# Attention without a common meeting of engines, an earlier convolution, and fillers ahead of a block's first values

**Profiler page.** The page is one execution under the profiler, slowest core; times in us unless marked ns, Lnnn a source line. Parts: engine busy times, 40 slices in busy tenths (PEclk is TensorE's granted clock), DMA queues, the critical chain, the costliest instruction groups (busy, mean ns, idle before and its releaser), DMA issues.

```text
span 2016.4 us, 47253 instructions; the slowest of 8 cores (1992.5 to 2016.4 us)
## 1 busy us (share of the span) xinstructions
PE 1640.9 (81%) x16553; PEld 844.1 (42%) x16774; DVE 1113.5 (55%) x1973; ACT 1453.6 (72%) x1727; POOL 387.2 (19%) x329
## 2 busy tenths in 40 slices
PE   1586775887778778898999988998988999996985
PEld 1464553555444434443334433433433333342432
DVE  2667666344555624456664446766354667454853
ACT  1787766667978887777888868888876888782520
POOL 2255655103633302100000110000111000011220
PEclk9876787789888877888999989999998999998997
DMA  9934421299677603521224531222543222344555
GB/s 213 226 111 147 156 82 45 41 154 134 121 154 167 189 12 124 170 81 53 64 62 119 178 115 62 70 60 57 162 132 116 59 64 69 101 140 143 167 173 188
DMA packets 134198, 235.83 MB, mean 117 GB/s; under 512 B 18576, under 2 KB 75696, under 8 KB 132948
## 3 DMA queue, kind: packets, MB, share of 16 engines
q1 hardware_dynamic: 113668, 186.08, 30.4%
q0 software_dynamic: 20304, 46.71, 12.4%
HBM read 236.41 MB, written 34.09 MB: 134 GB/s over the span
## 4 chain that ended last, share of the span: by engine, by line
PE 54%; DVE 15%; ACT 9%; issue 9%; DMA 7%; POOL 3%; SPq 2%; DVEq 1%; POOLq 0%; ACTq 0%
PE ps L1121 13%; PE ps L1108 13%; PE ps L1348 13%; PE ps L1364 5%; ACT arena L2108 5%; DMA arena<-x_rot 3%; PE ps L1306 2%; DMA arena<-w_ada_p 2%; ACT arena L2003 1%; DMA arena<-wdn_s 1%; PE ps L1165 1%; DVE arena L1888 1%; POOL arena L701 1%; DVE arena L1424 1%; DVE arena L1890 1%
## 5 line engine op out<-in xcount | busy, mean ns | idle before, releaser
L2108 ACT ACTIVATE arena<-ps 128x1024 bf16<-128x1024 f32 x1024 | 1030.3, 1027 | 256.2 <-PE ps L1108 214.8
L1108 PE MATMUL ps<-arena 64*128 64x512 bf16 x2048 | 429.4, 414 | 66.0 <-ACT arena L2108 63.7
L1121 PE MATMUL ps<-arena 128*128 128x65 bf16 x8192 | 455.7, 201 | 26.1 <-DVE arena L1612 19.4
L1121 PEld LDWEIGHTS ps<-arena 128*128 128x128 bf16 x8192 | 327.3, 101 | 287.1 <-issue 286.6
L1348 PE MATMUL ps<-arena 128*128 128x512 bf16 x1302 | 354.8, 387 | 43.7 <-DVE arena L1890 20.2
L1108 PEld LDWEIGHTS ps<-arena 64*128 64x128 bf16 x2048 | 103.4, 94 | 391.8 <-issue 373.8
L1364 PE MATMUL ps<-arena 128*128 128x512 bf16 x653 | 183.1, 393 | 25.0 <-DMA arena<-wdn_s 15.5
L933 POOL DMA_DIRECT2D x_s<-arena x17 | 9.9, 580 | 952.4 <-DVE arena L1822 952.4
L1348 PEld LDWEIGHTS ps<-arena 128*128 128x128 bf16 x1408 | 114.4, 99 | 125.9 <-issue 50.7
L1888 DVE SCALAR_TENSOR_TENSOR arena<-ps,arena 128x511 f32<-128x511 f32 x176 | 131.6, 748 | 20.2 <-ACT arena L2242 5.5
L1890 DVE SCALAR_TENSOR_TENSOR arena<-ps,arena 128x510 f32<-128x510 f32 x176 | 131.7, 749 | 19.4 <-DVE arena L1888 1.4
(11 more groups left out here) (146 smaller groups left out, 1896.5 us busy)
## 6 DMA issues: line engine op xcount, KB each, us to landing
arena<-wup_s SPq DMA_DIRECT2D x220, 256.0 KB, 2.7
arena<-wdn_s SPq DMA_DIRECT2D x176, 256.0 KB, 3.5
arena<-x_rot SPq DMA_DIRECT2D x32, 1024.0 KB, 11.1
wup_s<-w_up_p POOLq DMA_DIRECT2D x4, 2816.0 KB, 29.6
arena<-w_dn_p SPq DMA_DIRECT2D x22, 512.0 KB, 4.9
arena<-w_ada_p POOLq DMA_DIRECT2D x8, 1024.0 KB, 10.8
arena<-x_rot SPq DMA_DIRECT2D x16, 512.0 KB
x_s<-arena POOLq DMA_DIRECT2D x16, 512.0 KB, 5.0
```

Of the source, the lines that this page charges most:

```text
L1108: mm = e.matmul(ps[:, 2 * (G % 2) + kv, :], lhsT=kT[hp, kt * 128:(kt + 1) * 128], rhs=qT[hp, qb, :], start=True, stop=True)
L1121: mm = e.matmul(ps[:, 4 + kv, j * 65:(j + 1) * 65], lhsT=P[G % NP][:, kv, j * 128:(j + 1) * 128], rhs=Vx[:, kt, kv, :], start=(kt == 0 and ...
L2108: e.activation(out=P[G % NP], in_=ps[:, 2 * (G % 2):2 * (G % 2) + 2, :], func=AF.Exp, scale=0.125).then_inc(S("exp_rdy"), 1)
```

**Old kernel.**

| what | us |
|---|---|
| median of 3 runs (lowest, highest) | 2026.41 (2014.14, 2074.78) |
| profiled execution, its own time | 2017.98 |
| span of its slowest core | 2016.4 |
| PE busy in the span | 1640.9 (81%) |
| ACT busy | 1453.6 (72%) |
| DVE busy | 1113.5 (55%) |
| POOL busy | 387.2 (19%) |

**Reference program.**

```python
u = adaln_modulate(x, shift1, scale1)
q, k, v, glu = jnp.split(u @ w_in, split_cols, axis=-1)
q, k = apply_axial_rope(rms_norm(q)), apply_axial_rope(rms_norm(k))
attn = rms_norm(gqa_attention(q, k, v))          # 8 heads, 2 kv heads, width 64
a, g = jnp.split(glu, 2, axis=-1)
h = depthwise_conv(a * sigmoid(g))               # width 31, 512 channels
h = silu(layer_norm(h)) @ w_pw2
h = rms_norm(h)
x = layer_norm(ALPHA * x + gate1 * (concat([attn, h]) @ w_o))
u = adaln_modulate(x, shift2, scale2)
val, gt = jnp.split(depthwise_conv(u @ w_up), 2, axis=-1)   # width 3
x = layer_norm(ALPHA * x + gate2 * ((gelu(gt) * val) @ w_down))
```

**Change tried.** The table of the first 256 items is rearranged: mini values at items 14 to 21, the mini norm at 22, adaLN products from 25 every 6 items, convolution chunks from 26 every 42, and the convolution's norm (`zn`) one phase at a time between the tanh calls. `stage_end` is gone: an engine waits only for the others it needs, GpSimd issues its first two adaLN weight loads ahead of its drain, and the waits for the shuffled convolution input move from GpSimd to SyncE. At the first item of a query block the fillers stand between the scores and the values.

```diff
-        put(20 + i, "V", 0, i)
-        put(28 + i, "V", 1, i)
-    put(14, "Sx", 0)
-    put(16, "Sx", 1)
-    put(33, "norm")
+        put(14 + i, "V", 0, i)
+        put(18 + i, "V", 1, i)
+    put(9, "Sx", 0)
+    put(12, "Sx", 1)
+    put(22, "norm")
...
-    for h, s in enumerate(range(27, 83, 7)):
-        put(s, "M", h)
-        put(s + 1, "Mx", h)
+    for h in range(8):
+        put(25 + 6 * h, "M", h)
+        put(26 + 6 * h, "Mx", h)
     for c in range(5):
-        b = 36 + 40 * c if c < 4 else 196
+        b = 26 + 42 * c if c < 4 else 200
...
-            stats, rs, zn, th = b + 32, b + 35, b + 36, b + 38
-            zT, gap, r2, cT = b + 42, 5, b + 64, b + 70
+            stats, rs, zn, th, zT, gap, r2, cT = b + 32, b + 35, b + 36, b + 38, b + 45, 5, b + 68, b + 72
...
-        put(zn, "zn", c)
         for t in range(conv_nt(c)):
-            put(th + t, "th", c, t)
-            put(th + t + 1, "z", c, t)
+            put(zn + 2 * t, "zn", c, t)
+            put(th + 2 * t, "th", c, t)
+            put(th + 2 * t + 2, "z", c, t)
...
-        def stage_end(e, me, k):
-            e.drain().then_inc(S("stage_" + me), 1)
-            for other in ENGS:
-                if other != me:
-                    e.wait_ge(S("stage_" + other), k)
+        def stage_wait(e, others):
+            for other in others:
+                e.wait_ge(S("stage_" + other), 1)
...
# SyncE
-            stage_end(e, "sp", 1)
+            stage_wait(e, ("pe", "dve", "act", "pool"))
             e.dma_start(out=ws, in_=ws_d).then_inc(S("ws_in"), 16)
+            e.dma_start(out=cbc, in_=cbc_d).then_inc(S("cbc_in"), 16)
             e.dma_start(out=gbc, in_=badag_d).then_inc(S("badag_in"), 16)
+            (waits for the shuffled convolution input)
# GpSimd
-            (waits for the shuffled convolution input)
-            stage_end(e, "pool", 1)
+            e.wait_ge(S("xn_a"), NRM[NPOS - 1])
             load_wl(0)
             load_wl(1)
+            e.drain().then_inc(S("stage_pool"), 1)
+            stage_wait(e, ("pe", "dve", "act"))
# TensorE, items 256 to 1023 (items 64, 128 and 192 likewise)
-                att(256 + s)
+                ahead(256 + s)
+                if s % NKT:
+                    values(256 + s)
                 while done < PLAN[s]:
                     filler(done)
                     done += 1
+                if s % NKT == 0:
+                    values(256 + s)
# VectorE
-            stage_end(e, "dve", 1)
+            e.drain().then_inc(S("stage_dve"), 1)
+            stage_wait(e, ("pe", "act", "pool"))
```

More of the change, by code:

```diff
@@ L92, in first_quarter @@
         put(7 + i, "S", 1, i)
-        put(20 + i, "V", 0, i)
-        put(28 + i, "V", 1, i)
-    put(14, "Sx", 0)
-    put(16, "Sx", 1)
-    put(33, "norm")
[L98 to L101, removed]
-    for h, s in enumerate(range(27, 83, 7)):
-        put(s, "M", h)
-        put(s + 1, "Mx", h)
+        put(14 + i, "V", 0, i)
[3 more added lines that the diff above has]
+    put(22, "norm")
+    put(26, "rs")
+    put(28, "mout")
+    put(34, "W")
+    put(35, "Wx")
+    for h in range(8):
+        put(25 + 6 * h, "M", h)
+        put(26 + 6 * h, "Mx", h)
     for c in range(5):
-        b = 36 + 40 * c if c < 4 else 196
+        b = 26 + 42 * c if c < 4 else 200
         if c < 4:
@@ L118, in first_quarter @@
                 put(b + 4 * j + 3, "Ax", c, j)
-            stats, rs, zn, th = b + 16, b + 19, b + 20, b + 27
-            zT, gap, r2, cT = b + 42, 4, b + 51, b + 54
+            stats, rs, zn, th, zT, gap, r2, cT = b + 16, b + 19, b + 20, b + 26, b + 34, 5, b + 45, b + 48
         put(stats, "st", c)
         put(rs, "crs", c)
-        put(zn, "zn", c)
         for t in range(conv_nt(c)):
-            put(th + t, "th", c, t)
-            put(th + t + 1, "z", c, t)
+            put(zn + 2 * t, "zn", c, t)
+            put(th + 2 * t, "th", c, t)
+            put(th + 2 * t + 2, "z", c, t)
             put(zT + gap * t, "zT", c, t)
             put(zT + gap * t + 1, "zTx", c, t)
[L129 to L133, removed]
+            put(zT + gap * t + 3, "pw", c, t)
+            put(zT + gap * t + 4, "hp", c, t)
+            put(cT + 3 * t, "cT", c, t)
+            put(cT + 3 * t + 1, "cTx", c, t)
         put(r2, "r2", c)
@@ L746, in prog_sp @@
                     shuffle(e, *k)
-            stage_end(e, "sp", 1)
+            stage_wait(e, ("pe", "dve", "act", "pool"))
             e.dma_start(out=ws, in_=ws_d).then_inc(S("ws_in"), 16)
+            e.dma_start(out=cbc, in_=cbc_d).then_inc(S("cbc_in"), 16)
             e.dma_start(out=gbc, in_=badag_d).then_inc(S("badag_in"), 16)
-            e.dma_start(out=cbc, in_=cbc_d).then_inc(S("cbc_in"), 16)
+            for b in range(2):
+                e.wait_ge(S(f"h_mv{b}"), HMV[NGP][b])
+            for v in G_SP:
+                e.wait_ge(S(f"h_sp{v}"), 256)
+            e.wait_ge(S("hx_mv"), 16 * 32)
             for i in range(30):
@@ L1109, in qk, with ahead, values @@
                 mm.then_inc(S("pe_qk"), 1)
-            def att(G):
-                qb, kt = divmod(G, NKT)
+            def ahead(G):
                 if G + 2 < NITEM:
                     qk(G + 2)
+            def values(G):
+                qb, kt = divmod(G, NKT)
                 if kt == 0:
@@ L1273, in prog_pe @@
             for s in range(256):
-                att(s)
-                next(first)
+                ahead(s)
+                if s > 0 and s % NKT == 0:
+                    next(first)
+                    values(s)
+                else:
+                    values(s)
+                    next(first)
             def wo_aT(w, t):
@@ L1658, in conv_stats, with conv_zn @@
                 e.wait_ge(S("cv_mv"), c + 1)
[L1660 to L1664, removed]
+            def conv_zn(c, t):
+                n, q = conv_rows(c), conv_qs(c)[t]
+                if t == 0:
+                    e.wait_ge(S("cv_rs"), c + 1)
+                mine(e.scalar_tensor_tensor(out=hc[:n, q, :], in0=hc[:n, q, :], scalar=cmv[:n, q, 0:1], in1=cbc[:n, 0, :], op0=ALU.subtract, op1=ALU.mult))
                 wait_mine()
-                for q in conv_qs(c):
-                    e.scalar_tensor_tensor(out=hc[:n, q, :], in0=hc[:n, q, :], scalar=crs[:n, q:q + 1], in1=cbc[:n, 1, :], op0=ALU.mult, op1=ALU.add).then_inc(S("cv_b"), 1)
-                e.wait_ge(S("cv_b"), conv_base(c) + conv_nt(c))
+                e.scalar_tensor_tensor(out=hc[:n, q, :], in0=hc[:n, q, :], scalar=crs[:n, q:q + 1], in1=cbc[:n, 1, :], op0=ALU.mult, op1=ALU.add).then_inc(S("cv_b"), 1)
+                e.wait_ge(S("cv_b"), conv_base(c) + t + 1)
             def conv_z(c, t):
@@ L1770, in job_first @@
                         conv_stats(c)
-                    for (c,) in pieces("zn", s):
-                        conv_zn(c)
+                    for c, t in pieces("zn", s):
+                        conv_zn(c, t)
                     for c, t in pieces("z", s):
```

**Effect.** Run time stayed within half a per cent, down by 0.47%.

The changed kernel takes 2006.99 us (median of 16 runs); the kernel before, run beside it, 2024.76 us. The ratio, from which disturbed runs are left out (the medians have some), is 0.9953, 95% interval 0.9935 to 0.9971. That is about 9.5 us of 2018. The profiled execution took 2006.78 us, against 2017.98 us before.

A forecast was written before the change was run, and what follows sets the result against it. TensorE and ScalarE were taken to pace each other, an exponential of about 1.03 us per attention item, so only waits stopping one count. Gains of 4, 6 and 4 us sum to 14 of 2018; predicted 2010 us, range 1988 to 2032.

The forecast's parts named there:

- the first: Start of attention: TensorE's wait for the adaLN weight load goes, a wait for the mini norm's bank comes; gain 4 us.
- the third term: First values of a block after 750 us: fillers put ahead shorten the 15.4 us wait for VectorE; gain 4 us.
- the second: Norm by phase: ScalarE's tanh waits of 5.7 + 1.1 us for the four-phase norm nearly all go; gain 6 us.
- the prediction's own two waits: Start of attention: TensorE's stand for weights, about 411 to 416.6, goes; its wait for the bank, near 404 to 410, comes.
- The way to the other side: Early attention: GpSimd's later drain releases VectorE late, ScalarE and TensorE stall 10 to 15 us more, clock falls; near 2038 us.
- the rest and TensorE's granted clock: Outside the three gains: the rest, TensorE's granted clock and the final 190 us, stays as before.

**Why the prediction was right in its sum and wrong in its parts.**

The prediction said 2010 us, 1988 to 2032, from three gains of 4, 6 and 4 us (taken off the profiled 2018 us they give 2004). Measured were 2006.99 us and a ratio of 0.9953 [0.9935, 0.9971], some 9.5 us. The time and the direction were right; the sizes of the three terms were not. That the sum came out near is luck: the first and the third term gave nothing that shows, the second only in company with the new table, and a part of the gain lies where the prediction expected none.

**The main cause is the new synchronisation ahead of attention.** With this part alone, and table, norm and fillers as before, the ratio is 0.9968 [0.9944, 0.9991], and the first 64 items take 84.3 us instead of 91.9. The fillers alone give 1.002 [0.9989, 1.0051], the spread norm alone 1.0026 [1.0005, 1.0047]. What the table, the norm and the fillers add to the synchronisation is the step from 0.9968 to 0.9953, and the intervals overlap: no gain of theirs together is shown. Not tried were the new table alone and the changed kernel with the old synchronisation. The gain does not lie in the same place either: on the cores' mean the synchronisation alone gains 7.5 us by item 64 and 3.9 us after item 256; the changed kernel gains nothing by item 64, 4.3 us from there to 256, where it has less extra work left, and 4.4 us after that.

**The start of attention.** The prediction said that the 20.82 us weight load leaves the path, that a wait of some 6 us for the mini norm comes back because it stands behind VectorE's 19.56 us of builds, and that 4 us remain. The mechanism was right: TensorE stood for the mini norm from 400.2 to 406.45 us, 6.20 us, where 404 to 410 was forecast. The size was not, and the prediction's own two waits did not give it: 5.6 us that go and some 6 that come back leave nothing, and it counted 4. It also took the slowest core for all. In the kernel before, the weights were late by 4.8 to 6.0 us on four cores and by at most 0.9 on the others, 3.0 us on the mean; the wait for the mini norm came on all eight, 6.5 us on the mean. And the wait for weights did not go: with the products every 6 items, later ones waited 2.6 us for theirs on the cores' mean up to item 257, against 3.0 before and 0.04 with the synchronisation alone. Of the change nothing is left at item 64 (92.5 us against 91.9), though by then it has done one adaLN product and two of the sixteen parts of a convolution chunk more than the old order; and the synchronisation without the new table gives 7.5 us. So the new table's order costs what the new synchronisation gains at the start. With three of the four builds moved behind the mini norm in the changed kernel, the wait was gone and the first 64 items took 85.6 us; the ratio to the kernel before was 0.993 [0.99, 0.9961], which overlaps the changed kernel's. A stall also costs more than its idle time: behind the 6.20 us wait the product took 3.19 us, as it did behind the 5.97 us wait before; without a wait it took 1.67.

**The norm by phase.** The prediction gave 6 us, nearly all of ScalarE's wait for it. The step that failed is taking a wait of ScalarE for time of the kernel. The wait did fall, from 8.9 to 4.2 us on the cores' mean. But with the spread norm alone it fell to 0.9 us while ScalarE's wait for scores rose from 33.1 to 44.0 us, and the kernel was not faster. Where the spread norm counts is with the new places: with the norm put back there to all its phases at once, the ratio went to 1.0008 and the time to item 256 from 375.8 to 382.4 us, since the norm then stands right ahead of a block's end and the block's first values waited 14.1 instead of 4.4 us. The prediction did not look at where the new items fall in a block.

**The fillers ahead of a block's first values.** The prediction gave 4 us. It had named the reason why this was too much, that the plan often leaves no filler there, and then mis-sized it: one is left at 5 of 12 block starts, the wait from item 257 on fell from 15.1 to 14.9 us on the cores' mean in the changed kernel and to 13.6 us with the fillers moved alone, and that run shows no gain in time.

**The way to the other side.** The prediction feared that GpSimd's drain behind two weight loads would hold VectorE. The drain did grow from 8.40 to 21.96 us, but it began earlier too, and ended 17.5 us after the first exponential instead of 24.0 (slowest cores). It cost little: on the slowest core SyncE, which issues the builds' input, stood only 0.9 us for it. With the drain ahead of the loads the input was issued 1.3 us sooner and TensorE's wait was 11.2 us instead of 6.5 (cores' means), for the input then landed 9.2 us after its issue instead of 4.0, with the weights still being moved.

**What stays open.** From item 256 to the last exponential the five kernels with the new synchronisation need 1065.6 to 1068.0 us, the three without it 1070.7 to 1072.5. The prediction said that the rest and TensorE's granted clock stay. The summed waits of TensorE from item 257 on do not explain it (91.7 us before, 92.4 after). Its busy time does: on the six cores of each whose records are complete, 978.2 us before and 972.6 after for the same instructions, with a mean granted clock over all eight cores of 0.944 before and 0.950 after. The other kernels divide alike, 0.947 to 0.948 with the new synchronisation and 0.942 to 0.945 without it. Why the clock is higher there was not tried.

**What to carry to other kernels.**

A wait taken off the path is worth what the next wait behind it leaves: before moving work earlier, follow each bank and buffer that it needs to the engine that frees it, and look at what stands ahead in that engine's queue. Long work without a waiter (four builds in one piece) belongs behind short work with one. A single engine's wait becomes time only if the engine that it feeds has nothing else to wait for, so measure a part alone before adding it to a sum. And read a wait on every core before pricing it, for half of the cores may not have it.

**What the runs showed of the hardware.**

TensorE's granted clock after a stall. Windows of the changed kernel, core 0: before the 6.20 us wait, right behind it, and then (us, PE busy, PEld, DVE, ACT, POOL, PEclk, DMA share, GB/s):

```profile
392.00:400.00 8.00, 7.49 (x142) 5.08 (x140) 8.00 (x3) 6.82 (x8) 0.00 (x0) 1.00 0.37 118
406.40:411.40 5.00, 4.95 (x26) 2.28 (x25) 0.97 (x2) 1.05 (x2) 0.89 (x1) 0.50 0.00 0
411.60:417.00 5.40, 4.40 (x68) 2.85 (x68) 0.48 (x2) 5.27 (x7) 0.00 (x0) 1.00 1.09 169
```

The clock was at its upper level of 2.4 GHz before the wait, at 1.2 GHz (0.50) from 406.4 to 411.4 us, behind it, and then back at 2.4. With the new synchronisation alone, where there was no such wait, it stayed at 1.00:

```profile
405.20:410.00 4.80, 2.39 (x19) 0.98 (x16) 4.80 (x2) 2.07 (x3) 0.89 (x1) 1.00 0.02 3
```

The Trainium skill, "TensorE: Matmul & The Clock Gate", section on HAM oscillation, states that a long enough wait of TensorE for data puts it back to the lower clock; the trace agrees, with 0.50 behind 6.20 us of idle time. Idle time is not all that goes with the lower clock: in the same core's trace TensorE was busy for 11.50 us of 11.50 from 370 to 381.5 us, at 0.50.

GpSimd's drain took 21.96 us behind two 1 MB weight loads from its own queue (23.32 us in the kernel with the new synchronisation alone), and without them 8.40 us in the kernel before and 9.66 to 9.87 us with the drain put first. What it waited for was the landing: in the four kernels traced with the drain right behind the two loads it ended 4.30 us after the second load had landed, on each of the eight cores (32 times of 32), whether that landing came at 364.75 or at 384.88 us.

A 304 KB load landed 2.69 us after its issue with the weight loads landed (2.69 to 6.11 us on the eight cores of the changed kernel), and 9.41 us after it with weight loads under way (7.93 to 11.37 us with the drain put first). The Trainium skill, "DMA: Bandwidth & Descriptors", section "Queues, rings and completion order", states that each DMA engine takes turns between the queues that have work for it; the slower landing agrees with that.
